# A mixer and mixture-of-experts layer on one core: a reordered opening, and a last expert pair whose down projections come last, the final one by output halves

**Profile.** One profiled execution on the slowest core, in us unless ns is written; L12 is line 12 of the kernel. 1 busy time (PEld: TensorE's weight loads), 2 busy tenths in 40 slices (PEclk: granted clock), 3 DMA queues, 4 the chain that ended last, 5 costly groups with the idle time before them and its releaser, 6 DMA issues.

```text
span 1108.1 us, 11104 instructions
## 1 busy us (share of the span) xinstructions
PE 1053.1 (95%) x4897; PEld 506.2 (46%) x4897; DVE 318.7 (29%) x541; ACT 101.6 (9%) x167; POOL 5.0 (0%) x17
## 2 busy tenths in 40 slices
PE   9999999999999999999989989989999989999995
PEld 7845445354545454544333434443433333343442
DVE  3798887421212121212111212121111212111114
ACT  0021112110101010101000101010101000000101
POOL 1000000000000000000000000000000000000000
PEclk9999999999999999999999998999999999999998
DMA  9925797999999999999999999999999999999992
GB/s 296 416 102 205 292 421 283 350 430 428 427 432 434 428 432 429 431 431 429 431 431 428 430 434 434 426 429 432 434 428 428 431 435 431 428 426 434 429 415 116
DMA packets 28787, 437.84 MB, mean 395 GB/s; under 512 B 3616, under 2 KB 4192, under 8 KB 6624
## 3 DMA queue, kind: packets, MB, share of 16 engines
q1 hardware_dynamic: 28336, 436.86, 93.5%
q10 hardware_dynamic: 400, 0.23, 0.1%
HBM read 435.80 MB, written 1.05 MB: 394 GB/s over the span
## 4 chain that ended last, share of the span: by engine, by line
PE 56%; DMA 38%; DVE 3%; SPq 2%; issue 1%; ACT 0%; DVEq 0%
DMA arena<-in_w_gu_dram 36%; PE bank L1077 24%; PE bank L1122 11%; PE bank L837 8%; PE wide L1060 4%; PE bank L1052 3%; DMA arena<-in_w_in_dram 3%; PE bank L971 1%; PE bank L1090 1%; PE bank L1110 1%; SPq L427 0%; PE bank L1098 0%; PE bank L948 0%; DVE xs L1510 0%; PE wide L818 0%
## 5 line engine op out<-in xcount | busy, mean ns | idle before, releaser
L1077 PE MATMUL bank<-arena,feat 128*64 128x512 f32 x2048 | 470.2, 607 | 38.7 <-DMA arena<-in_w_gu_dram 38.0
L1077 PEld LDWEIGHTS bank<-arena,feat 128*64 128x64 f32 x2048 | 206.1, 140 | 285.8 <-issue 178.8
L1122 PE MATMUL bank<-arena,work 128*64 128x512 f32 x1024 | 226.8, 595 | 0.5
L1638 DVE TENSOR_SCALAR work<-bank 128x512 f32<-128x512 f32 x32 | 22.1, 692 | 417.3 <-PE bank L1077 417.3
L1122 PEld LDWEIGHTS bank<-arena,work 128*64 128x64 f32 x1024 | 70.7, 137 | 140.9 <-issue 127.9
L1670 DVE COPY feat<-bank 64x512 f32<-64x512 f32 x32 | 22.0, 689 | 236.7 <-PE bank L1110 236.7
L837 PE MATMUL bank<-arena,work 128*128 128x512 f32 x144 | 63.9, 593 | 0.0
L686 ACT ACTIVATE bank<-work 128x512 f32<-128x512 f32 x32 | 19.2, 601 | 477.5 <-DVE work L1638 477.5
L1060 PE MATMUL wide<-feat,work 128*128 128x512 f32 x128 | 59.2, 605 | 0.9 <-DVE feat L1670 0.9
L1052 PEld LDWEIGHTS bank<-work,xs 128*128 128x128 f32 x480 | 54.7, 192 | 9.4 <-issue 9.4
L1052 PE MATMUL bank<-work,xs 128*128 128x128 f32 x480 | 57.6, 278 | 0.0
(11 more groups left out here) (176 smaller groups left out, 482.2 us busy)
## 6 DMA issues: line engine op xcount, KB each, us to landing
arena<-in_w_gu_dram SPq DMA_DIRECT2D x44, 4096.0 KB, 44.1
arena<-in_w_down_dram SPq DMA_DIRECT2D x22, 4096.0 KB, 45.2
arena<-in_w_gu_dram SPq DMA_DIRECT2D x18, 2048.0 KB, 17.4
arena<-in_w_gu_dram SPq DMA_DIRECT2D x32, 1024.0 KB, 15.7
arena<-in_w_down_dram SPq DMA_DIRECT2D x9, 2048.0 KB, 16.2
arena<-in_w_down_dram SPq DMA_DIRECT2D x16, 1024.0 KB, 21.5
arena<-in_w_in_dram SPq DMA_DIRECT2D x14, 1024.0 KB, 24.3
arena<-in_w_gu_dram SPq DMA_DIRECT2D x4, 3072.0 KB, 44.8
```

What stands on the lines that cost most here:

```text
L1077: mm = pe.matmul(ps[half * CAP:(half + 1) * CAP, :], xg[:, k, i, :], w[:, col:col + 512], start=(k == 0 and j == 3), stop=(last and j < 3))
L1122: mm = pe.matmul(down_ps[part:part + CAP, :], actT[:, k % 4, k // 4, :], w[:, (k % 2) * D + half * 512:(k % 2) * D + (half + 1) * 512], st ...
L1638: dve.tensor_scalar(gate_c, gate_ps[:, :], SW_LIMIT, None, ALU.min).then_inc(gate_clamped, 1)
```

**Old kernel.**

| | us |
|---|---|
| three timed runs, median (range) | 1108.73 (1106.83 to 1109.86) |
| profiled execution, its own time | 1109.89 |
| its span in the trace | 1108.1 |
| PE busy | 1053.1 (95%) |
| DVE busy | 318.7 (29%) |
| ACT busy | 101.6 (9%) |
| idle of PE in the gate and up products, mostly on loads of w_gu | 38.7 |
| loads | 437.84 MB, mean 395 GB/s |
| granted TensorE clock | 0.985 |

**Reference program.**

```python
def reference(x, ...):
    h = hybrid_mixer(x, ...)            # in-projection, windowed attention with sinks, pooling, gates, out-projection
    x = layer_norm(DEEPNORM_ALPHA * x + h, ln1_g, ln1_b)
    h = topk_moe(x, ...)                # top 4 of 32
    return layer_norm(DEEPNORM_ALPHA * x + h, ln2_g, ln2_b)

def expert(e, xb):
    gu = xb @ w_gu[e] + b_gu[e]                            # 1024 -> 2048
    gate = jnp.minimum(gu[:, :D_FF], 7.0)
    up = jnp.clip(gu[:, D_FF:], -7.0, 7.0)
    act = (up + 1) * (gate * jax.nn.sigmoid(1.702 * gate))
    return act @ w_down[e] + b_down[e]                     # 1024 -> 1024
# out[token] = sum over its four experts of gate weight * expert row
```

**Modification.** Opening: the k and v inputs come in three chunks rather than four, the router's loads go behind those of the biases, and VectorE does the first softmax shift ahead of T1 of the second gate block. First experts: the four residual products leave the first pair, the first combine (pair two) starts the banks, and the residual is added in the ninth pair (LATER = 16). Last pair: its loads come in the order gate and up of expert 30, of expert 31, down of 30, down of 31, and w_down of 31 by output halves from an array of its own; the products follow that order, the transposes of 31 and of the spread stand inside the down product of 30, the fillers go, expert 30 gets a combine of its own, and the last down product and combine are done by output halves.

```diff
...
+LATER = 16
...
+FIRST_KS = [(0, 2), (2, 5), (5, 8)]
...
+ENDING = NORM2 + 1
...
 def unit(e, j):
 
     g = PER * e + j
-    if g < FIRST_ONES or e == NE - 1:
+    if g < FIRST_ONES or e == NE - 1 or (e == NE - 2 and j >= KD):
         size = 1
     elif e < FIRST_FOURS:
...
+        act_of = {NE - 2: room(ENDING)[:, 0:512], NE - 1: room(ENDING)[:, 512:1024]}
+        act_of = {x: a.rearrange("p (f h j) -> p f h j", f=4, h=2) for x, a in act_of.items()}
+        spread_of = room(ENDING)[:, 1024:1536].rearrange("p (t i j) -> p t i j", t=NT, i=4)
+        spreadT_of = room(ENDING)[:, 1536:2048].rearrange("p (t h q) -> p t h q", t=NT, h=2)
+        ye_of = [room(ENDING + 1)[:, h * 512:(h + 1) * 512] for h in range(2)]
+        ending_free = (NE - 2) * PER + ENDING + 1 - half_of(NE - 2, 0)[0] + 1
...
-            for c in range(4):
-                ks = slice(2 * c, 2 * c + 2)
+            for c, ks in enumerate(FIRST_KS):
+                ks = slice(*ks)
                 sp.dma_start(feat[:, ks, :], x_t[:, ks, :]).then_inc(kv_in[c], 16)
                 sp.dma_start(slot("kv", k=KD)[:, ks, :], w_in[KV0 // 256, :, ks, :]).then_inc(kv_in[c], 16)
...
@@ -419,10 +431,10 @@
                     sp.dma_start(cols[:, :], columns).then_inc(small_in, 16)
                     sp.dma_start(bv[:, :], b_v.partition_broadcast(P)).then_inc(small_in, 16)
                     sp.dma_start(sink_b[:, :], sinks[0].partition_broadcast(P)).then_inc(small_in, 16)
+                if name == "q1":
+                    sp.dma_start(bias_raw, biases).then_inc(bias_in, 16)
                     sp.dma_start(wrt[:, :, :], w_router).then_inc(router_in, 16)
                     sp.dma_start(br_row[:, :], b_router[0].partition_broadcast(P)).then_inc(router_in, 16)
-                if name == "q1":
-                    sp.dma_start(bias_raw, biases).then_inc(bias_in, 16)
                 if name == "u1":
                     sp.dma_start(wmix[:, :, :], w_pool_mix).then_inc(wmix_in, 16)
                     sp.dma_start(gate_row, b_gates.partition_broadcast(P)).then_inc(gate_in, 16)
...
+
             def load(e, j, n):
 
                 pos = half_of(e, j)[0]
-                sp.dma_start(room(pos, n), span(e, j, n)).then_inc(half_full[pos], 16)
+                src = last_v[:, (j - KD) * HALF:(j - KD + n) * HALF] if e == NE - 1 and j >= KD else span(e, j, n)
+                sp.dma_start(room(pos, n), src).then_inc(half_full[pos], 16)
 
             def take_over(pos):
                 load(pos // PER, pos % PER, 1)
@@ -495,12 +510,13 @@
             sp.wait_ge(logits_ready, NT)
             sp.dma_start(ln_g, ln1_g[0].partition_broadcast(P)).then_inc(ln1_in, 16)
 
-            for e in range(HALVES // PER, NE):
-                for j in range(HALVES % PER if e == HALVES // PER else 0, PER):
-                    first, size = unit(e, j)
-                    if j == first:
-                        sp.wait_ge(half_free, PER * e + j + size - HALVES)
-                        load(e, j, size)
+            order = [(e, j) for e in range(HALVES // PER, NE - 2) for j in range(PER)][HALVES % PER:]
+            order += [(e, j) for js in (range(KD), range(KD, PER)) for e in (NE - 2, NE - 1) for j in js]
+            for e, j in order:
+                first, size = unit(e, j)
+                if j == first:
+                    sp.wait_ge(half_free, PER * e + j + size - HALVES)
+                    load(e, j, size)
 
             sp.wait_ge(half_free, NE * PER - HALVES + 1)
             sp.dma_start(ln2_gain, ln2_g[0].partition_broadcast(P)).then_inc(ln2_in, 16)
@@ -702,15 +718,26 @@
                                ACT.Copy).then_inc(spreadT_ready, 1)
                 take_rows(2 * q + 1, 1)
 
-            for q in range(NE // 2):
-                pair(q, more=(q < NE // 2 - 1))
+            for q in range(NE // 2 - 1):
+                pair(q)
+            take_sigmoid(NE - 2)
+            take_sigmoid(NE - 1)
+            act.wait_ge(spread_turned, NE // 2)
+            act.activation(spreadT_of, gate_ps[:, :].rearrange("p (t h q) -> p t h q", t=NT, h=2),
+                           ACT.Copy).then_inc(spreadT_ready, 1)
+            take_rows(NE - 2, 0)
             act.wait_ge(flag_ready, 1)
             over = act.value_load(most_i[0:1, 0:1], min_val=0, max_val=SEQ)
             with act.If(over > CAP):
+                act.wait_ge(down_done, NE)
+                act.sem_inc(ye_ready, 1)
                 take_gathered(NE // 2)
                 with act.Fori(NE // 2, ROUNDS * NE // 2 - 1) as q:
                     pair(q)
                 pair(ROUNDS * NE // 2 - 1, more=False)
+            for h, ps in enumerate((down_ps, up_ps)):
+                act.wait_ge(last_down, h + 1)
+                act.activation(ye_of[h], ps[:, :], ACT.Copy).then_inc(last_rows, 1)
...
             kps, vps = take("k"), take("v")
             kv_w = slot("kv", k=KD)
-            for c in range(4):
+            for c, ks in enumerate(FIRST_KS):
                 pe.wait_ge(kv_in[c], 2 * 16)
-                for k in (2 * c, 2 * c + 1):
+                for k in range(*ks):
                     mk = pe.matmul(kps[:, 0:SEQ], kv_w[:, k, 0:P], xT[:, k, :], start=(k == 0), stop=(k == KD - 1))
                     for t in range(NT):
...
@@ -1055,14 +1082,14 @@
                     if k % 4 == 3:
                         mm.then_inc(gathered, 1)
 
-            def combine(t, half, stop):
+            def combine(t, half, stop, start=False):
 
                 return pe.matmul(wide[:, 2 * t + half, :], spreadT[:, t, half, :], ye[half],
-                                 start=False, stop=stop, skip_group_check=True)
+                                 start=start, stop=stop, skip_group_check=True)
 
             def residual(t, half):
 
-                pe.matmul(wide[:, 2 * t + half, :], alpha_id, xs[:, t, halves[half]], start=True, stop=False,
+                pe.matmul(wide[:, 2 * t + half, :], alpha_id, xs[:, t, halves[half]], start=False, stop=False,
                           skip_group_check=True)
...
@@ -1090,16 +1117,17 @@
                     mm = pe.transpose(turn_ps[:, f * P:(f + 1) * P], up_c[:, f * P:(f + 1) * P], ident[:, :])
                 mm.then_inc(act_turned, 1)
 
-            def turn_spread(q):
+            def turn_spread(q, spread=spread, step=1):
 
                 pe.wait_ge(spread_ready, q + 1)
                 for t in range(NT):
                     for h in range(2):
                         mm = pe.transpose(gate_ps[:, (2 * t + h) * P:(2 * t + h + 1) * P],
-                                          spread[:, t, h:h + 2, :].rearrange("p i j -> p (i j)"), ident[:, :])
...
                 mm.then_inc(spread_turned, 1)
 
-            def down(n, i, e, spot):
+            def down(n, i, e, spot, acts=actT, middle=None):
 
 
                 pe.wait_ge(ye_ready, n + 1)
@@ -1114,12 +1142,14 @@
                 bias(0, True)
                 pe.wait_ge(actT_ready, n + 1)
                 for k in range(KD):
+                    if k == KD // 2 and middle is not None:
+                        middle()
                     w, got, count, freed = spot(KD + k // 2)
                     if k % 2 == 0:
                         pe.wait_ge(got, count)
                     for half in range(2):
                         part = CAP * (half ^ i)
-                        mm = pe.matmul(down_ps[part:part + CAP, :], actT[:, k % 4, k // 4, :],
+                        mm = pe.matmul(down_ps[part:part + CAP, :], acts[:, k % 4, k // 4, :],
                                        w[:, (k % 2) * D + half * 512:(k % 2) * D + (half + 1) * 512],
                                        start=(k == 0 and half == 1), stop=(k == KD - 1 and half == 0))
                     if k % 2 and freed is not None:
@@ -1151,13 +1181,12 @@
                 pe.wait_ge(spreadT_ready, q + 1)
                 pe.wait_ge(ye_ready, n + 1)
                 pe.wait_ge(ye2_ready, n + 1)
-                for t in range(NT):
-                    for half in range(2):
-                        if es[0] == 0:
-                            pe.wait_ge(gained, 1)
-                            residual(t, half)
-                        else:
-                            combine(t, half, False)
+                if ahead and es[0] != 0:
+                    for t in range(NT):
+                        for half in range(2):
+                            combine(t, half, False, es[0] == 2)
+                            if es[0] == LATER:
+                                residual(t, half)
                 turn_act(n)
                 open_gate_up(1, es[1])
                 down(n, 0, es[0], first)
@@ -1167,22 +1196,79 @@
                     pe.wait_ge(ye2_ready, n + 2)
                     gather(q + 1)
                     pe.wait_ge(xg_ready, 2 * q + 1)
-                elif ahead:
-                    keep_busy(turn_ps, 11)
                 turn_act(n + 1)
                 turn_spread(q)
                 if more:
```

(143 more changed lines are left out.)

**Estimate beforehand.** The prediction took the weight stream to bound the kernel from about 220 us on. Opening 1.7, first pair 1.2 and last pair 0.8 summed to 3.7 us, less a little for the branch: 1108.7 - 3.4 = 1105.3 us, range 1102.5 to 1108.2.

**After the run.** Change in run time: +0.46%.

| | before | changed |
|---|---|---|
| median of 5 runs each, us | 1109.28 | 1113.62 |
| range, us | 1106.83 to 1109.86 | 1113.23 to 1115.16 |
| span in the trace, us | 1108.1 | 1112.6 |
| granted clock | 0.985 | 0.981 |

The ratio is 1.0046 (95% interval 1.0035 to 1.0058): the changed kernel is slower by 0.46%, some 5 us, outside the range that I gave. The ratios in this document are estimates, each with its interval, and not plain ratios of the medians.

A forecast was written before the change was run, and what follows sets the result against it.

The forecast's parts named there:

- less a little for the new branch position: Last pair: deduction from the 3.7 us sum for the branch now between the products, leaving 3.4 us less.
- my way to the other side: Expert 30's combine takes 3.67 us, branch and waits stall some 3, opening's gain is lost: near 1112 us; slower 0.06.
- Last pair without the jump: Last pair: PE, not the last load, ends it; fillers, new combine, added wait and small savings net 0.8 us less.
- the fillers (2.55 away): Last pair: the filler's 2.55 us of PE work go.
- a combine of its own for expert 30: Last pair: an added combine estimated at 1.8 us, half of 3.67, its 64-row halves running side by side.
- one more wait for rows: Last pair: one added wait for copied rows between down product and combine, 1.1 us.
- The rest of that sum, 1.2: Last pair: a combine under the copies saves 0.9 us, small waits 0.3.
- Opening: the term: Opening: with the softmax shift first, the second score product's 1.71 us wait goes and everything behind comes 1.7 us earlier.
- the new chunks are worth little: Opening: the new input chunks and the router's place gain little, as PE runs through there; no size given.
- the term of 1.2 us: First pair: without the residual's 3.70 us rooms come free earlier, and the stream regains about 1.2 us, no more.
- 2.9: Opening and first pair together: the forecast gains of 1.7 and 1.2 us.

**Why the prediction was wrong.**

**The outcome and its cause.** I forecast 3.4 us less, 1105.3 us; the changed kernel took 1113.62 us where the kernel before took 1109.28, 0.46% more. The cause is a jump. Between expert 30's combine and the last output halves TensorE's program holds the conditional block of overflow rounds, which these inputs skip. In the changed kernel TensorE was idle there for 4.10 us, and its granted clock fell from 1.00 (2.4 GHz) to 0.50 (1.2 GHz), so that the products behind took longer. With the block taken out of TensorE's program the changed kernel took 1108.22 us, ratio 0.9999 to the kernel before instead of 1.0046: 5.2 us given back. With the block cut to a single instruction (the short block), compare and branch still in place, it took 1107.28 us, ratio 0.9986, and the idle time was gone as well. So neither the test nor the branch costs, but the distance to the target, behind some 310 instructions as the program lists them.

What the jump waits for is in the trace as well: the instructions behind it are fetched. Besides the queues of the loads the profile has DMA queues of the kind "instruction". Their rows have the packets, the MB and the share of the 16 engines. For the whole run the changed kernel has one transfer of 16 KB more in q8 than the same kernel with the block taken out of TensorE's program, which comes second here (the kernel before has 41, and 39 without its block):

```profile
q8 instruction: 40, 0.66, 0.2%
```

```profile
q8 instruction: 39, 0.64, 0.2%
```

In the changed kernel one of them stands inside the idle time. This row is of the window 1086.1 to 1086.2 us, in which the transfer began; 67.4% of 16 engines' 0.1 us is 1.08 us:

```profile
q8 instruction: 1, 0.02, 67.4%
```

It was over near 1087.2 us, and TensorE went on at 1088.72, some 1.5 us later. With the block moved to stand directly behind the down product, a like transfer of 1.07 us began between 1081.5 and 1081.6 us, just before TensorE ran out of products (1081.76), and TensorE went on at 1084.23, 1.6 us after its end. That q8 serves TensorE is a reading: its count changed when TensorE's program alone did. The Trainium skill, Runtime: NRT & Kernel Launch, section Instruction fetch mechanics, states the mechanism: "A taken branch whose target isn't in the current 2-page window forces a DMA fetch of the target page before execution can continue". The long and the short block and these transfers agree with it.

**The step that failed: "less a little for the new branch position".** The change put the branch between the last products, and I took off 0.3 us for that; in my way to the other side, branch and other waits together had some 3 us. It cost 6.50 us. A stretch that all kernels share gives its true size: from the start of the combine behind the last pair's first gate and up products to the first operation of the second normalization.

| kernel | stretch in the trace, us |
|---|---|
| before | 43.49 (1056.06 to 1099.55) |
| before, block taken out | 43.49 (1055.45 to 1098.94) |
| changed | 49.21 (1054.86 to 1104.07) |
| changed, block taken out | 42.71 (1053.67 to 1096.38) |
| changed, block of one instruction | 42.70 (1056.60 to 1099.30) |
| changed, block ahead of the waits of expert 30's combine | 45.83 (1054.86 to 1100.69) |

The jump is worth 49.21 - 42.71 = 6.50 us: 4.10 of idle time, and the stretch from the first output half to the last combines takes 10.97 us (1088.72 to 1099.69) in place of 8.63 (1083.37 to 1092.00), 2.34 for the clock. The rest is the small gaps around.

**Why the profile of before didn't show it.** The kernel before has the same block, and without it took 1108.96 us, ratio 0.9998 (0.9984 to 1.0013): its jump was free. The stretch in the table is 43.49 us with the block and without. The jump stood behind a 7.09 us down product with all its data at hand, and TensorE had no gap there, though two transfers of q8 began while it worked (in the windows 1086 to 1087 and 1091 to 1092 us), where there is one without the block. So the sequencer had issued that product ahead of the engine and made the jump while the engine worked. The change put a wait for copied rows and only 1.99 us of combine ahead of the jump, and the products of the last output halves behind it. The block moved to stand directly behind the down product gave a time of 1109.87 us, ratio 1.0004. It left 2.47 us of idle time, of which 0.88 is a wait for copied rows that is there without the jump too, and the combine behind it ran at the lower clock (3.52 us for 1.99): the stretch is 3.12 us longer than without the block, in place of 6.50. So the same jump was about half covered. Products issued ahead are what covers; the Trainium skill, Advanced Engine Details and Errata, section Engine Queue Depths, gives TensorE's queue as 64 deep. The down product and its bias in the kernel before are 34 matmul records with as many weight loads, about as much as such a queue holds, and its free jump agrees.

**Last pair without the jump: right.** I forecast 0.8 us less there, from the fillers (2.55 away), a combine of its own for expert 30 (1.8, measured 1.99) and one more wait for rows (1.1, and 1.10 from the down product's end to the combine, of which the trace gives 0.88 as the wait). The rest of that sum, 1.2, comes to 1.3. The two kernels without the long jump have 0.78 and 0.79 us less in the stretch than the kernel before. Neither half waited for its weights there, so TensorE and not the last load ends the pair.

**Opening: the term right in the trace, but no safe gain in the time.** I gave 1.7 us to the first softmax shift ahead of T1, a sum of weight blocks. With that edit alone the gate products began 1.69 us earlier (60.86 for 62.55) and the first expert 1.72, and the kernel took 1106.79 us, ratio 0.9989 (0.9975 to 1.0003). In the profiled run of the whole change only 0.41 was left (62.14), since the second input chunk, now of three k blocks, made TensorE wait 1.61 us, with 0.53 us left of it at the first q projection, and later projections waited another 1.45 us for loads (0.34 and 1.11) where the kernel before waited 1.07. Such load waits differ from run to run: in six profiles with the shift moved the gate products began between 59.77 and 63.09 us, in the two without it at 62.55 and 63.65. What does hold in all of them is that the wait of the second score product, 1.71 and 2.70 us without the move, is gone with it. That the new chunks are worth little because TensorE runs through there was not so in this run. What they cost or give is open: TensorE waited 0.50 to 1.61 us for the second chunk in four of the five profiles that have them, but the first q projection began at 13.77 to 14.35 us with them and at 13.28 to 14.39 in the three profiles with the old chunks.

**First pair: the term of 1.2 us was lost to the clock.** I counted the 3.70 us of residual products as work to be saved, which would let rooms of the ring come free earlier and the stream of weights regain 1.2 us. But those products had covered the SwiGLU. Without them TensorE waited 2.39 us for VectorE, and behind that wait the clock fell in four of five profiles and stretched the down product to 8.02 to 8.56 us, where 7.09 is usual. From the first expert's start to the second's it is 27.6 us in the changed kernel (194.00 to 221.62) and was 27.2 before (194.07 to 221.25). Only where the clock held did it shrink, to 26.1 with the short block (194.95 to 221.08), and there the stream regained about as much as I forecast: in 205 to 240 us the DMA engines were 1.00 busy, against 0.97 in the kernel before and 0.96 in the changed one, which is about 1 us of the 35 (an estimate from these shares). In the changed kernel the hole in the stream at 215 to 220 us stayed, 0.63 busy for 0.75. So the wait left about 1 us of the 3.70, and the clock, which I had not thought of, took it. Opening and first pair together, without the new last pair, took 1107.55 us, ratio 0.9992 (0.9981 to 1.0003): under 1 us less where I counted 2.9.

**The sum as it came out.** Between 0 and 2 us less for opening and first pair (the interval of the run with these two alone), 0.8 less for the last pair, 6.5 more for the jump: 3.7 to 5.7 more, against the measured 0.46%, 5.1 us. The two profiled executions close on their own: the stretch of the table began 1.20 us earlier in the changed kernel and was 5.72 longer, and their spans differ by 4.5.

**What to carry to other kernels.**

A long conditional block that is never entered was free here only where the engine had enough issued work in its queue to live on while the sequencer jumped over it. When a change moves work across such a block, ask how many microseconds of products with no open wait stand directly ahead of it, and put it behind a long run of those. Before work is taken out of a gap or moved away, look at what latency it covers: here 3.70 us of useful products in the place of a SwiGLU wait were worth 1.05 us to save where the clock held, and cost up to 0.4 us where it fell.

**What the runs showed of the hardware.**

A jump over some 310 listed instructions of TensorE cost 4.10 us of idle time behind 1.99 us of products that had just waited, and nothing behind 7.09 us of issued products. Over one instruction it cost nothing that the timeline shows. In the two profiles in which TensorE stood idle for it, an instruction transfer of 16 KB and 1.1 us began near the idle time or in it, and TensorE went on 1.5 to 1.6 us after that transfer's end.

An idle time of 2.4 us can be followed by half the clock. Behind the wait of 2.39 us in the first pair it fell from 1.00 to 0.50 in the changed kernel (the window 213 to 215 us), and not at all in the kernel with the short block, with the same wait:

```profile
213.00:215.00 2.00, 2.00 (x8) 0.56 (x8) 0.16 (x1) 0.00 (x0) 0.00 (x0) 0.50 1.05 451
```

```profile
213.00:215.00 2.00, 1.98 (x12) 0.73 (x12) 0.69 (x1) 0.00 (x0) 0.00 (x0) 1.00 1.05 451
```

The first of these is the changed kernel, the second the one with the short block. The same wait was followed by the lower clock in four profiles of five. So a wait that is no longer covered can cost more than its own length, and by how much differs from run to run.
